# Modulation vectors as columns, merged weight loads and re-timed load issues in one fused transformer layer

## The chip, the cores and the metric

The kernel runs on all 8 cores of one Trainium2 chip, one sample of the batch on each core; the cores don't talk to each other. The metric is the device time in microseconds of the slowest core. The time before is the median of three runs. Engines are named as in the profile: PE is TensorE, PEld its weight loads, DVE is VectorE, ACT is ScalarE, POOL is GpSimd, SP is SyncE, which only issues DMAs here.

## The reference, cut to what matters

```python
# x (8, 4096, 1024), ctx (8, 256, 1024), c (8, 1024), c_ctx (1024,), one layer
sh1, sc1, g1, sh2, sc2, g2 = split(silu(c) @ w_ada + b_ada, 6)          # w_ada (1024, 6144)
csh1, csc1, ...            = split(silu(c_ctx) @ w_ada + b_ada, 6)
hx = rmsnorm(x, norm1_g) * (1 + sc1) + sh1
hc = rmsnorm(ctx, norm1_g) * (1 + csc1) + csh1
q, k, v, rq, rk, rv, rg, ga, gb = split(hx @ w_in)                       # w_in (1024, 6656)
o_na  = neighbourhood_attention(q, k, v, context k and v, relative bias)
o_ret = groupnorm(bidirectional_retention(rope(rq), rope(rk), rv)) * silu(rg)
x = x + g1 * ((sigmoid(ga) * (o_na @ w_pna) + sigmoid(gb) * (o_ret @ w_pret)) @ w_out)
h2 = rmsnorm(x, norm2_g) * (1 + sc2) + sh2
x = x + g2 * ((silu(a) * val) @ w_down)      # a, val = split(conv3(h2 @ w_up))
return rmsnorm(x, final_norm_g)
```

The change touches the first line (the parts sh1 and sc1 for sample and context), the loads of `w_in`, and the times at which several other loads are issued.

## The kernel before, in words

Each engine runs one long program with waits on semaphores; the order of work on every engine is written out by slots. There are four parts.

**The beginning** (`sp0`, `pool0`, `act0`, `pe0`, `dve0`). SP loads the constants, token tiles 0 to 2, then the first 2048 columns of `w_ada` (8 MB in f32) in four pieces `t_wa` of two rows of 128 each, then four more token tiles (`sp1_x`). PE transposes the tiles 0 to 2 (`pe1_xT`, line 964) and forms sh1 and sc1 as two rows: for each of the 8 row blocks k it takes `sc[:, k, :]` (silu of c and of c_ctx, 128 by 2) as stationary operand and streams four times 512 columns of `t_wa` (line 467: 8 times 4 matmuls in f32, which the trace shows as 64 records, two for each). ACT and DVE copy the four banks to the row tile `t_arow`, and 16 little matmuls, one per run of 128 columns, turn the rows into columns in PSUM (line 474; two rows of 128 as stationary, 2 columns moving). There are 16 such matmuls, again with two records each. DVE adds the bias (line 486) and forms the scale and shift columns (`mod_ok`), which ACT and DVE apply to the transposed tiles (`act1_hx` line 1111, `dve1_hx` line 1124). POOL meanwhile issues the seven loads of `w_in` with a cast to bf16, 512 columns each, in the order k, v, rk, r0, r1, q, rq (line 438). Only POOL's queue can cast; SP's loads run on another queue of the same 16 DMA engines.

**Stage 1** (`sp1`, `act1`, `pe1`, `dve1`, `pool1`). It loops over 244 slots and a tail of 17. A slot holds one group of input projection (`pe1_group`, 8 matmuls, lines 946 and 954), whose kind k, v, q, rq, rk, r0 or r1 picks its weight tile, and the attention, transposes and retention state updates placed beside it by tables: `x_at` says in which slot token tile m is transposed, `ad_slot` in which slot each of the 128 steps of the remaining four modulation vectors runs on DVE (`dve1_ad`, lines 1134 and 1137, with a load `t_war` of 128 KB each, three buffers, issued by `sp1_war` when the step three earlier has run). After eight steps PE sums over the partitions (`pe1_ad`, line 1002: two matmuls, four records, with 128 by 128 of the f32 accumulator as stationary and one column moving). In each slot SP goes through a fixed list: the load of token tile m + 2 (line 627), which waits until ACT has normalised the tile in that buffer (`a_xn`), the rope tables, the stores of rotated keys, values, modulated tokens (`hxT`, 1 MB once a band of 28 slots), queries, and last the `t_war` loads. At slot 18 SP loads the bias table `t_btab`. POOL issues, at each third slot from 30 to 207, one of 60 DRAM to DRAM casts of weights needed later (`pool1_wb`, line 1348).

**Stage 2** (gates, retention, projections) runs on PE alone as the bound, and shares SBUF with stage 1's buffers.

**The FFN** (`sp5`, `pe5`, `act5`, `dve5`, `pool5`) goes through 16 half passes q over 512 tokens, 11 steps F each, 16 matmuls of 512 columns per step (`pe5_up`, line 2088). `sp5_load` fetches the tokens of pass q + 1, `t_h2b`, as pass q starts, behind the 1.4 MB store `hT_lo`. POOL issues 8 loads with a cast for the second half of the FFN's weights: six of `t_wu` and two of `t_wd`, one at each step F from 11 to 18 (`pool5_wu`, lines 2238 and 2242). They are needed from q = 8, F = 88, on.

## Time and profile before

| what | value |
|---|---|
| time, median of three runs | 2445.0 us (2396.32 to 2552.09) |
| the profiled execution's own time | 2390.64 us |
| its span (core 5, the slowest) | 2389.1 us |
| spans of the eight cores | 2372.1 to 2389.1 us |
| granted TensorE clock over the span | 0.981 to 0.987 of full speed |
| instructions | 49325 |

The profile shows one execution, of the slowest core, and its time is its span plus 1.5 us around it. In the rows of the trace, times are microseconds from the span's start unless they say ns; "idle before" and the bracket at the end of a row say how long the engine stood still ahead of it and what it waited for. L467 is line 467 of the kernel. SPq is SP's queue of DMA issues.

### The profile page before, as it was taken

The numbers are of one execution on the slowest core, as the hardware profiler recorded it, in microseconds if no ns is written. First come the engines' busy times: TensorE is split into PE (matmuls) and PEld (weight loads), VectorE is DVE, ScalarE is ACT, GpSimd is POOL, SyncE is SP. The second block draws the span as 40 slices with busy tenths as digits, with TensorE's granted clock in tenths as the row PEclk, the third lists the DMA queues.
The fourth block names the chain that finished last, engine by engine and source line by source line (L and its number), as shares of the span: only waits on it lengthen the run. The fifth ranks groups of instructions, "written<-read, shape, count | busy, mean of one in ns | idle before, by whom it ended". The sixth has DMA issues, their size and how long they took to land.

```text
span 2389.1 us, 49325 instructions; the slowest of 8 cores (2372.1 to 2389.1 us)
## 1 busy us (share of the span) xinstructions
PE 2265.0 (95%) x15770; PEld 1293.0 (54%) x15770; DVE 1418.5 (59%) x2943; ACT 1084.7 (45%) x1658; POOL 987.0 (41%) x1582
## 2 busy tenths in 40 slices
PE   6888998998987999999999998989999999999998
PEld 2444544554555777777777774434444444444443
DVE  1367767776775455555555546767778445554462
ACT  3355655665666333333333334555656223432241
POOL 1133223322223665556556544534434334433433
PEclk9999999999997999999999999999999999999999
DMA  9987677777738444443443362996342312233112
GB/s 255 212 176 151 164 175 171 167 173 168 172 120 251 121 121 128 126 118 111 127 135 108 89 197 82 130 156 99 63 101 77 113 62 87 78 113 113 53 60 97
DMA packets 286460, 311.64 MB, mean 130 GB/s; under 512 B 108592, under 2 KB 236608, under 8 KB 284736
## 3 DMA queue, kind: packets, MB, share of 16 engines
q1 hardware_dynamic: 260624, 272.30, 40.0%
q0 software_dynamic: 25584, 36.18, 11.8%
q8 instruction: 133, 2.18, 0.4%
q14 instruction: 119, 0.97, 0.2%
HBM read 244.65 MB, written 112.47 MB: 149 GB/s over the span
## 4 chain that ended last, share of the span: by engine, by line
PE 83%; DMA 5%; DVE 3%; issue 3%; ACT 3%; SPq 2%; POOL 1%; DVEq 0%; ACTq 0%; POOLq 0%
PE psum_all L2088 24%; PE psum_all L2119 13%; PE psum_all L1652 9%; PE psum_all L954 9%; PE psum_all L1665 5%; PE psum_all L1715 5%; PE psum_all L1674 4%; PE psum_all L946 4%; DMA t_war<-w_ada 3%; PE psum_all L1661 2%; DMA t_h2b<-hx2T 2%; PE psum_all L467 1%; PE psum_all L1036 1%; DVE t_rtmp L1185 1%; DVE t_T L1208 1%
## 5 line engine op out<-in xcount | busy, mean ns | idle before, releaser
L2088 PE MATMUL psum_all<-t_h2b,t_wu 128*128 128x512 bf16 x2816 | 611.2, 380 | 7.8 <-DMA t_h2b<-hx2T 7.8
L2088 PEld LDWEIGHTS psum_all<-t_h2b,t_wu 128*128 128x128 bf16 x2816 | 275.7, 98 | 340.7 <-issue 10.2
L2140 ACT ACTIVATE t_ct<-psum_all,t_cv 128x512 f32<-128x512 f32 x352 | 271.5, 777 | 241.6 <-PE psum_all L2088 235.4
L2186 DVE SCALAR_TENSOR_TENSOR t_ct<-psum_all,t_cv,t_ct 128x512 f32<-128x512 f32 x352 | 259.9, 747 | 126.0 <-ACT t_ct L2140 126.0
L2193 DVE SCALAR_TENSOR_TENSOR t_ct<-psum_all,t_cv,t_ct 128x512 f32<-128x512 f32 x352 | 246.5, 742 | 0.0
L1652 PE MATMUL psum_all<-t_hx,t_wg 128*128 128x256 bf16 x1792 | 213.9, 273 | 0.0
L1772 ACT ACTIVATE t_th<-psum_all 128x512 f32<-128x512 f32 x128 | 76.4, 597 | 295.2 <-PE psum_all L1652 295.2
L1652 PEld LDWEIGHTS psum_all<-t_hx,t_wg 128*128 128x128 bf16 x1792 | 174.1, 98 | 25.6
L1872 DVE SCALAR_TENSOR_TENSOR t_m<-t_th,psum_all 128x512 f32<-128x512 f32 x128 | 87.9, 687 | 167.9 <-PE psum_all L1665 165.9
L785 ACT ACTIVATE t_PT<-t_T 128x512 bf16<-128x512 f32 (+1 forms) x192 | 114.5, 612 | 120.6 <-DVE t_T L1208 117.3
L2119 PE MATMUL psum_all<-t_wd,t_hTlo 128*128 128x512 bf16 x704 | 162.4, 379 | 0.0
L2119 PE MATMUL psum_all<-t_wd,t_hTB 128*128 128x512 bf16 x704 | 162.4, 379 | 0.0
L2271 POOL TENSOR_TENSOR t_hTA<-t_ct 128x512 bf16<-128x512 f32 (+1 forms) x88 | 96.0, 1091 | 156.3 <-ACT t_ct L2146 155.8
L2151 ACT ACTIVATE t_junk<-t_x 128x1024 bf16<-128x1024 f32 x32 | 33.8, 1056 | 269.5 <-POOL t_x L2293 269.5
L1957 POOL TENSOR_TENSOR t_mT<-t_m 128x256 bf16<-128x256 f32 x128 | 93.1, 727 | 149.2 <-DVE t_m L1872 149.2
L1295 POOL TENSOR_TENSOR t_qkr<-t_rtmp 128x256 bf16<-128x256 f32 x64 | 48.2, 753 | 255.7 <-DVE t_rtmp L1185 255.6
L1208 DVE TENSOR_TENSOR t_T<-psum_all,t_btab 128x256 f32<-128x256 f32 (+2 forms) x272 | 124.4, 511 | 31.4 <-PE psum_all L1036 18.6
L2293 POOL TENSOR_TENSOR t_x<-t_tmp,t_x1b 128x512 f32<-128x512 f32 x64 | 80.9, 1264 | 149.6 <-DVE t_tmp L2203 149.6
L954 PE MATMUL psum_all<-t_w1r,t_hx 128*128 128x512 bf16 x544 | 128.6, 380 | 4.5 <-DVE t_hx L1124 2.4
L1665 PE MATMUL psum_all<-t_oretT,t_wpr 128*128 128x256 bf16 x1024 | 132.7, 273 | 0.0
L1715 PE MATMUL psum_all<-t_wo,t_mT 128*128 128x512 bf16 x512 | 115.9, 379 | 3.6 <-DVE t_h L1892 3.6
L2146 ACT ACTIVATE t_ct<-t_ct 128x512 f32<-128x512 f32 (+1 forms) x176 | 109.3, 621 | 19.5 <-DVE t_ct L2193 19.5
(196 smaller groups left out, 3854.3 us busy)
## 6 DMA issues: line engine op xcount, KB each, us to landing
t_xt<-x SPq DMA_DIRECT2D x61, 512.0 KB, 5.3
t_war<-w_ada SPq DMA_DIRECT2D x128, 128.0 KB, 3.9
x<-t_x SPq DMA_DIRECT2D x32, 512.0 KB, 3.9
t_h2b<-hx2T SPq DMA_DIRECT2D x16, 1024.0 KB, 12.2
t_x1b<-x SPq DMA_DIRECT2D x32, 512.0 KB, 4.4
y<-t_x SPq DMA_DIRECT2D x32, 512.0 KB, 2.9
t_hTlo<-hT_lo SPq DMA_DIRECT2D x8, 1408.0 KB, 9.8
hT_lo<-t_hTA SPq DMA_DIRECT2D x6, 1408.0 KB, 13.7
```

The source lines that it names most:

```text
L785: w.e.activation(PT_all[:, u % 4, c0:c1], src, AF.Exp).then_inc(S1["a_P"].sem, 1)
L954: i = w.e.matmul(pb[:, :], tok, w1[kind][:, ko, :], start=(ko == 0), stop=(ko == 7))
L1208: i = w.e.tensor_tensor(Tv[:, :, ra - r0:rb - r0, :], Sv[:, :, ra - r0:rb - r0, :], btab[:, tt // 3, e0:e0 + rb - ra, e:8:2, :].rearrange( ...
L1652: i = w.e.matmul(pb[:, half * 256:(half + 1) * 256], wg[:, k, half * 1024 + fc * 128:half * 1024 + (fc + 1) * 128], hb[:, k, :], start=(k ...
L1665: i = w.e.matmul(pb[:, 256:512], wpr[:, k, fsl], oretT[:, B % 2, k, :], start=(k == 0), stop=(k == 7))
L1715: k = w.e.matmul(pb[:, :], mT[:, B % 2, fc, col2(i)], wo[:, fc, nh * 512:(nh + 1) * 512], start=(fc == 0), stop=(fc == 7))
L2088: i = w.e.matmul(banks[RB[(N2 + u) % 6]][:, 0:FB], wu[:, k, part * 1408 + fp * 128:part * 1408 + (fp + 1) * 128], h2b_r[q % 2][:, k, :], s ...
L2119: i = w.e.matmul(banks[4 + nh][:, :], src, wd[:, fp, nh * 512:(nh + 1) * 512], start=(fp == 0), stop=(fp == 21))
L2140: w.e.activation(ct_all[:, F % 3, part, 0:FB], banks[RB[(N2 + u) % 6]][:, 0:FB], AF.Identity, scale=cw[:, fch, 2:3], bias=cbias[:, fch:fch ...
L2146: w.e.activation(ct_all[:, F % 3, 0, lo:FB + 2], ct_all[:, F % 3, 0, lo:FB + 2], AF.Silu).then_inc(S5["a_si"].sem, 1)
L2186: w.e.scalar_tensor_tensor(ct[:, 1:FB + 1], pu[:, 0:FB], cw[:, fch, 1:2], ct[:, 1:FB + 1], ALU.mult, ALU.add).then_inc(S5["v_c1"].sem, 1)
L2193: w.e.scalar_tensor_tensor(ct[:, 2:FB + 2], pu[:, 0:FB], cw[:, fch, 0:1], ct[:, 2:FB + 2], ALU.mult, ALU.add).then_inc(S5["v_c2"].sem, 1)
```

## The change

It has five parts.

1. The first two modulation vectors are formed as columns directly. For each block k and each of the 16 column blocks n, PE takes the 128 by 128 block of `t_wa` as stationary operand and streams the two columns of `sc`, summing over k in one PSUM bank. That is 128 matmuls in f32. The row tile, its four copies and the 16 transposing matmuls go.
2. The seven loads of `w_in` become four: k with v, then rk with r0 and r1, then q, then rq. Each group waits for the whole piece it lies in. The tiles lie elsewhere in SBUF, and so POOL's `pool2_kz` now also waits for the last projection group.
3. The first three token tiles of stage 1 (3 to 5) come one slot earlier; ACT applies the modulation to tiles 1 and 4 instead of 1, 3 and 5, DVE to the others. For tiles 6 to 10, ACT's sum of squares comes four slots ahead of use instead of seven, POOL's root three instead of five.
4. SP issues the `t_war` loads near the start of its slot instead of at its end, and the loads of token tiles 13 on two slots later, when nothing has to be waited for. The table `t_btab` is loaded in two halves with a semaphore each.
5. The 60 casts on POOL's queue run from slot 66 to 209, five in twelve slots, instead of from 30 on at each third one. The FFN's 8 loads are issued at F = 14, 23, 32, up to 77, instead of 11 to 18.

```diff
@@ -257,7 +257,10 @@
     O_T = O_K1 + 5120 + 2048 + 20 * 1040 + 2080
 
     T = region(0)
-    w1 = {kind: T("t_w1" + kind, [128, 8, 512], BF16) for kind in ("r1", "k", "v", "q", "rq", "rk", "r0")}
+    w1rq = T("t_w1rq", [128, 8, 512], BF16)
+    w1kv = T("t_w1kv", [128, 8, 1024], BF16)
+    w1q = T("t_w1q", [128, 8, 512], BF16)
+    w1r = T("t_w1r", [128, 8, 1536], BF16)
     hx_all = T("t_hx", [128, 2, 8 * 512], BF16)
     xt_all = T("t_xt", [128, 2, 1024], F32)
     war = T("t_war", [128, 3, 256], F32)
@@ -288,7 +291,6 @@
     qring = [qring0, qring1]
 
     wa = [region(O_WPN)("t_wa0", [128, 2, 2048], F32), region(O_BTAB)("t_wa1", [128, 6, 2048], F32)]
-    arow = region(O_WG + 8192)("t_arow", [2, 2048], F32)
     xh = [nc.alloc_sbuf_tensor_at("t_xh%d" % i, [128, 1024], F32, offset=o) for i, o in enumerate(
         (BASE + O_K1, BASE + O_T, BASE + O_T + 4096))]
     sc = C("cc").rearrange("p (k t) -> p k t", t=2)
@@ -365,15 +367,15 @@
         return [Ev(nc.alloc_semaphore("%s%d" % (name, i))) for i in range(n)]
 
 
-    S0 = sems("cst_ld gbc_st c_set c_silu ident_bf ada_pe row_v row_a p_col mod_ok "
+    S0 = sems("cst_ld gbc_st c_set c_silu ident_bf a_hx p_col mod_ok "
               "v_ad p_ad v_gc")
     wa_ld = slots("wa_ld", 4)
-    S0["a_hx"] = S0["row_a"].after(2)
-    w1_ld = {kind: Ev(nc.alloc_semaphore("w1_ld_" + kind)) for kind in ("k", "v", "rk", "r0", "r1", "q", "rq")}
+    w1_ld = {kind: Ev(nc.alloc_semaphore("w1_ld_" + kind)) for kind in ("kv", "r", "q", "rq")}
     war_ld = slots("war_ld", 3)
 
-    S1 = sems("btab_ld xy_ld oT_st p_ip a_ip v_ip g_qk p_S v_T a_P p_PV p_ot a_ot a_z v_z p_sf a_sf s0_st sf_st")
+    S1 = sems("xy_ld oT_st p_ip a_ip v_ip g_qk p_S v_T a_P p_PV p_ot a_ot a_z v_z p_sf a_sf s0_st sf_st")
     x_ld = slots("x_ld", 5)
+    btab_ld = slots("btab_ld", 2)
     rope_ld = slots("rope_ld", 2)
     hx_st = slots("hx_st", 2)
     kr_st = slots("kr_st", 2)
@@ -398,7 +400,7 @@
 
 
     for one, n_one, two in (("p_xt", 34, "p_up"), ("p_qt", 32, "p_dn"), ("a_ss", 34, "a_c0"), ("a_xn", 34, "a_si"),
-                            ("a_qT", 32, "a_sq2"), ("v_hx", 31, "v_c1"), ("v_sf", 70, "v_c2"), ("v_rec", 64, "v_gd"), ("v_on", 64, "v_y"),
+                            ("a_qT", 32, "a_sq2"), ("v_hx", 32, "v_c1"), ("v_sf", 70, "v_c2"), ("v_rec", 64, "v_gd"), ("v_on", 64, "v_y"),
                             ("g_ms1", 34, "g_ms2"), ("g_rs1", 34, "g_rstd2"), ("g_kzf", 35, "g_x2")):
         S1[one] = Ev(nc.alloc_semaphore(one + "_then_" + two))
         S5[two] = S1[one].after(n_one)
@@ -411,7 +413,8 @@
     ssA, rtA, rsA = smalls[:, 56:90], smalls[:, 90:124], smalls[:, 124:158]
 
 
-    W1COL = {"q": 0, "k": 512, "v": 1024, "rq": 1536, "rk": 2048, "r0": 2560, "r1": 3072}
+    W1OF = {"q": ("q", w1q, 0), "k": ("kv", w1kv, 0), "v": ("kv", w1kv, 512), "rq": ("rq", w1rq, 0),
+            "rk": ("r", w1r, 0), "r0": ("r", w1r, 512), "r1": ("r", w1r, 1024)}
 
     def wada(k):
         return wa[0][:, k, :] if k < 2 else wa[1][:, k - 2, :]
@@ -433,10 +436,9 @@
         w.wait_ge(S0["c_set"], 1)
         for m in range(3):
             pool1_rs(w, m)
-        for kind in ("k", "v", "rk", "r0", "r1", "q", "rq"):
-            c0 = W1COL[kind]
-            w.e.dma_start(out=w1[kind][:, :, :], in_=w_in_d[:, c0:c0 + 512].rearrange("(k p) n -> p k n", p=128)
-                          ).then_inc(w1_ld[kind].sem, 16)
+        for piece, dst, c0, n in (("kv", w1kv, 512, 1024), ("r", w1r, 2048, 1536), ("q", w1q, 0, 512), ("rq", w1rq, 1536, 512)):
+            w.e.dma_start(out=dst[:, :, :], in_=w_in_d[:, c0:c0 + n].rearrange("(k p) n -> p k n", p=128)
+                          ).then_inc(w1_ld[piece].sem, 16)
         for m in range(3, 6):
             pool1_rs(w, m)
 
@@ -449,9 +451,6 @@
             act1_xn(w, m)
         act1_sq(w, 3)
         act1_xn(w, 3)
-        for c in (1, 3):
-            w.wait_ge(S0["ada_pe"], c + 1)
-            w.e.copy(arow[:, c * 512:(c + 1) * 512], banks[c][0:2, :]).then_inc(S0["row_a"].sem, 1)
         act1_hx(w, 1)
         act1_sq(w, 4)
 
@@ -463,15 +462,9 @@
         w.wait_ge(S0["c_silu"], 1)
         for k in range(8):
             w.wait_ge(wa_ld[k // 2], 16)
-            for c in range(4):
-                i = w.e.matmul(banks[c][0:2, :], sc[:, k, :], wada(k)[:, c * 512:(c + 1) * 512],
-                               start=(k == 0), stop=(k == 7))
-                if k == 7:
-                    i.then_inc(S0["ada_pe"].sem, 1)
-        for c in range(4):
-            w.wait_ge(S0["row_a" if c % 2 else "row_v"], c // 2 + 1)
-            for n in range(4 * c, 4 * c + 4):
-                i = w.e.matmul(pcol[:, n, :], arow[:, n * 128:(n + 1) * 128], C("ident")[0:2, 0:2], start=True, stop=True)
+            for n in range(16):
+                i = w.e.matmul(pcol[:, n, :], wada(k)[:, n * 128:(n + 1) * 128], sc[:, k, :],
+                               start=(k == 0 and n == 0), stop=(k == 7), skip_group_check=True)
         i.then_inc(S0["p_col"].sem, 1)
 
     def dve0(w):
@@ -479,9 +472,6 @@
         w.e.tensor_copy(identb[:, :], C("ident")).then_inc(S0["ident_bf"].sem, 1)
         w.e.tensor_copy(identp[:, :].rearrange("p (g q r) -> p g r q", g=2, r=4),
                         C("ident").rearrange("p (g r q) -> p g r q", g=2, r=4)).then_inc(S0["ident_bf"].sem, 1)
-        for c in (0, 2):
-            w.wait_ge(S0["ada_pe"], c + 1)
-            w.e.tensor_copy(arow[:, c * 512:(c + 1) * 512], banks[c][0:2, :]).then_inc(S0["row_v"].sem, 1)
         w.wait_ge(S0["p_col"], 1)
         w.e.tensor_tensor(modcol, pcol, C("bada", 0, 16).unsqueeze(2).broadcast_to([128, 16, 2]), ALU.add
                           ).then_inc(S0["mod_ok"].sem, 1)
@@ -548,7 +538,7 @@
     x_at, q_at, o_at = {}, {}, {}
     for m in range(3, 34):
         n_, i_ = divmod(m - 2, 4)
-        x_at[i_ if n_ == 0 else 25 + 4 * i_ if n_ == 1 else slot0(n_ - 1) + 7 * i_] = m
+        x_at[i_ - 1 if n_ == 0 else 25 + 4 * i_ if n_ == 1 else slot0(n_ - 1) + 7 * i_] = m
     for t in range(32):
         q_at[slot0(t // 4) + (17, 20, 26, 29)[t % 4]] = t
     for s_, qt in end_of_qt.items():
@@ -605,7 +595,7 @@
 
     xt_of = [0, 1, 2, 3, 4, 0, 1] + [(m - 7) % 2 for m in range(7, 34)]
 
-    ACT_HX = (1, 3, 5)
+    ACT_HX = (1, 4)
 
     def hx_done(w, m):
         w.wait_ge(S1["v_hx"], m + 1 - sum(a <= m for a in ACT_HX))
@@ -724,17 +714,21 @@
                 w.wait_ge(S0["v_gc"], 18)
                 w.e.dma_start(out=gbc_d[:, :].rearrange("o (i p) -> (o i) p", p=128), in_=aacc[0:16, 0:128]
                               ).then_inc(S0["gbc_st"].sem, 16)
-            m = x_at.get(s + 1, 0)
-            if 5 <= m < 32:
-                sp1_x(w, m + 2)
             if s == 42:
                 for n in range(3):
                     sp1_war(w, n)
+            for n in ad_slot.get(s - 1, ()):
+                if n + 3 < 128:
+                    sp1_war(w, n + 3)
+            if 5 <= x_at.get(s + 1, 0) < 11:
+                sp1_x(w, x_at[s + 1] + 2)
+            if 11 <= x_at.get(s - 1, 0) < 32:
+                sp1_x(w, x_at[s - 1] + 2)
             if s == 18:
-                w.wait_ge(S0["row_v"], 2)
-                w.wait_ge(S0["row_a"], 2)
-                w.e.dma_start(out=btab[:, :, :, :, :].rearrange("p t e h q -> p (t e h q)"), in_=rpbg_d[:, :]
-                              ).then_inc(S1["btab_ld"].sem, 16)
+                w.wait_ge(S0["p_col"], 1)
+                for ct in range(2):
+                    w.e.dma_start(out=btab[:, ct, :, :, :].rearrange("p e h q -> p (e h q)"),
+                                  in_=rpbg_d[:, ct * NE * 128:(ct + 1) * NE * 128]).then_inc(btab_ld[ct].sem, 16)
             kind, n, t = groups[s - 2] if 2 <= s < NS + 2 else (None, 0, 0)
             if kind == "rk" and n < 8 and t + 2 < 32:
                 sp1_rope(w, t + 2)
@@ -755,10 +749,6 @@
                 sp1_oT(w, o_at[s - 2] // 4)
             if s - 2 in s_at and s_at[s - 2] % 2 == 1:
                 sp1_sf(w, s_at[s - 2] // 2)
-            for n in ad_slot.get(s - 1, ()):
-                if n + 3 < 128:
-                    sp1_war(w, n + 3)
-
 
     def act1_sq(w, m):
         w.wait_ge(x_ld[xt_of[m]], 16 * x_nth(m))
@@ -871,12 +861,14 @@
             if s - 1 in s_at and s_at[s - 1] % 2 == 1:
                 act1_sf(w, s_at[s - 1] // 2)
             if s < 2:
-                act1_xn(w, x_at[s + 2])
+                act1_xn(w, s + 4)
             if s + 1 in x_at and x_at[s + 1] >= 6:
                 act1_xn(w, x_at[s + 1])
             if s == 0:
                 act1_sq(w, 5)
-            if s + 7 in x_at:
+            if s + 4 in x_at and x_at[s + 4] < 11:
+                act1_sq(w, x_at[s + 4])
+            if s + 7 in x_at and x_at[s + 7] >= 11:
                 act1_sq(w, x_at[s + 7])
             if 0 <= s - TAB < 4:
                 act2_tab(w, s - TAB)
@@ -937,13 +929,14 @@
         B = 0 if n == 8 else n + 1
         hx = hx_r[B % 2]
         pb = banks[ring_bank(("g", s))]
-        w.wait_ge(w1_ld[kind], 16)
+        piece, w1, c0 = W1OF[kind]
+        w.wait_ge(w1_ld[piece], 16)
         hx_done(w, 1 if n == 8 else 4 * n + 5)
         pe1_free(w, ("g", s))
         if kind in ("k", "q"):
             ntok = 256 if n == 8 else 512
             for ko in range(8):
-                i = w.e.matmul(pb[:, 0:ntok], w1[kind][:, ko, t * 128:(t + 1) * 128], hx[:, ko, 0:ntok], start=(ko == 0), stop=(ko == 7))
+                i = w.e.matmul(pb[:, 0:ntok], w1[:, ko, c0 + t * 128:c0 + (t + 1) * 128], hx[:, ko, 0:ntok], start=(ko == 0), stop=(ko == 7))
         else:
             i_ = t % 4
             for ko in range(8):
@@ -951,7 +944,7 @@
                     tok = hx[:, ko, i_ * 128:(i_ + 1) * 128]
                 else:
                     tok = hx[:, ko, i_ // 2 * 256 + i_ % 2:i_ // 2 * 256 + 256:2]
-                i = w.e.matmul(pb[:, :], tok, w1[kind][:, ko, :],
+                i = w.e.matmul(pb[:, :], tok, w1[:, ko, c0:c0 + 512],
                                start=(ko == 0), stop=(ko == 7))
         i.then_inc(S1["p_ip"].sem, 1)
 
@@ -1192,7 +1185,7 @@
         n, tt, kind, g, first, last = pairs[p]
         if kind == "c":
             return
-        w.wait_ge(S1["btab_ld"], 16)
+        w.wait_ge(btab_ld[tt // 3], 16)
         w.wait_ge(S1["s0_st"], 16)
         for e in range(2):
             u = 2 * p + e
@@ -1351,13 +1344,15 @@
         for s in range(NSLOT):
             if s < NS:
                 pool1_qk(w, s)
-            if s % 3 == 0 and 30 <= s < 30 + 180:
-                pool1_wb(w, s // 3 - 10)
+            if 66 <= s < 210 and (s - 66) * 5 % 12 < 5:
+                pool1_wb(w, (s - 66) * 5 // 12)
             if s >= NS:
                 pool1_join(w, s - NS)
             if s + 1 in s_at and s_at[s + 1] % 2 == 0:
                 pool1_kzf(w, s_at[s + 1] // 2)
-            if s + 5 in x_at:
+            if s + 3 in x_at and 6 <= x_at[s + 3] < 11:
+                pool1_rs(w, x_at[s + 3])
+            if s + 5 in x_at and x_at[s + 5] >= 11:
                 pool1_rs(w, x_at[s + 5])
 
     def C2(name):
@@ -1924,6 +1919,7 @@
 
     def pool2_kz(w, j):
         K2_ok(w, j)
+        w.wait_ge(S1["p_ip"], NS)
         w.wait_ge(S2["p_st"], 2 * j)
         w.e.tensor_tensor(Kz[:, :].rearrange("p (h d) -> p h d", h=4),
                           K2(j).rearrange("p (h d) -> p h d", h=4),
@@ -2319,8 +2315,8 @@
             pool5_h(w, F)
             if F < 4:
                 pool5_drain(w, F)
-            if 11 <= F < 19:
-                pool5_wu(w, F - 11)
+            if 14 <= F < 86 and F % 9 == 5:
+                pool5_wu(w, F // 9 - 1)
             q = F // 11
             if F % 11 == 10 and q > NB5:
                 pool5_out(w, q - NB5 - 1)
```

## Rows read from the trace of the kernel before

**Rows 1.** The page: busy time of each engine

```profile
PE 2265.0 (95%) x15770; PEld 1293.0 (54%) x15770; DVE 1418.5 (59%) x2943; ACT 1084.7 (45%) x1658; POOL 987.0 (41%) x1582
```

**Rows 2.** Busy time by stretch: stretch, length, engines, clock, DMA share, GB/s

```profile
110.00:725.00 615.00, 552.38 (x5304) 300.62 (x5303) 437.74 (x1077) 371.39 (x613) 183.87 (x278) 0.97 0.71 167
...
1600.00:2389.00 789.00, 780.18 (x3615) 353.53 (x3613) 459.68 (x651) 323.68 (x481) 317.63 (x672) 1.00 0.32 87
```

**Rows 3.** The timeline of the beginning: start, length, engine, line, operation

```profile
2.92 3.06 SPq L425 DMA_DIRECT2D t_wa<-w_ada  x4
...
17.75 0.88 POOL L438 DMA_DIRECT2D t_w1v<-w_in  x1
...
19.00 30.06 PE L467 MATMUL psum_all<-t_wa,sb_cst 128*2 128x512 f32 x64
...
20.66 0.13 PEld L467 LDWEIGHTS psum_all<-t_wa,sb_cst 128*2 128x2 f32 x1 [0.72 <-issue]
...
25.29 0.09 PEld L467 LDWEIGHTS psum_all<-t_wa,sb_cst 128*2 128x2 f32 x1 [0.34 <-issue]
...
48.98 4.97 PE L474 MATMUL psum_all<-sb_cst,t_arow 2*128 2x2 f32 x32
...
57.76 3.57 PE L946 MATMUL psum_all<-t_hx,t_w1k 128*128 128x256 bf16 x16 [3.81 <-ACT t_hx L1111]
```

**Rows 4.** Time from issue to landing: the four t_wa, then t_w1v

```profile
DMA to landing us min/median/max: 13.8/23.3/34.9
...
t_w1v<-w_in POOLq DMA_DIRECT2D x1, 1024.0 KB, 39.5
```

**Rows 5.** The two DMA queues from 25 to 30 us: packets, MB, share

```profile
q1 hardware_dynamic: 153, 1.24, 77.8%
q0 software_dynamic: 155, 0.16, 24.2%
```

**Rows 6.** Busy time by stretch, as in Rows 2, around line 474's records

```profile
49.00:51.00 2.00, 2.00 (x19) 2.00 (x19) 0.00 (x0) 0.58 (x1) 0.00 (x0) 1.00 1.03 177
52.00:53.00 1.00, 1.00 (x7) 1.00 (x6) 0.00 (x0) 0.00 (x0) 0.00 (x0) 0.50 1.15 145
```

**Rows 7.** Small f32 products: core 3's chain; line 1002, durations in ns

```profile
48.36 3.67 PE psum_all L474 x32
...
L1002 PEld LDWEIGHTS psum_all<-sb_smalls,t_aacc x64: 186/192/338, 198.8 to 698.7; 128*128 128x128 f32 x64
```

**Rows 8.** Waits of stage 1: us in total, times, longest; then DVE's

```profile
ACT t_xn L766 <- DMA t_xt<-x: 5.8, 3, 4.1
...
SPq L164 <- ACT t_xn L771: 54.2, 12, 6.8
...
PE psum_all L1002 <- DVE t_aacc L1137: 7.3, 2, 6.5
...
  DMA t_war<-w_ada: 33.3, 13
```

**Rows 9.** The timeline from 380 to 405 us

```profile
382.78 0.39 SPq L639 DMA_DIRECT2D hxT<-t_hx  x1
...
386.99 0.40 SPq L696 DMA_DIRECT2D t_war<-w_ada  x1
...
404.28 0.48 DVE L1137 SCALAR_TENSOR_TENSOR t_aacc<-t_war,sb_cst,t_aacc 128x256 f32<-128x256 f32 x1 [6.95 <-DMA t_war<-w_ada]
```

**Rows 10.** POOL's casts: issue times of the first kind; their queue, 215 to 325 us

```profile
L1348 POOL DMA_DIRECT2D wgb<-w_in x24: 517/580/636, 125.8 to 314.7; - x24
...
q0 software_dynamic: 2079, 4.20, 29.7%
```

**Rows 11.** The FFN's start: PE's wait, the load it waits for, the stretch after

```profile
PE psum_all L2088 <- DMA t_h2b<-hx2T: 7.8, 1, 7.8
...
t_h2b<-hx2T SPq DMA_DIRECT2D x1, 1024.0 KB, 40.5
...
1580.00:1590.00 10.00, 9.13 (x36) 3.87 (x37) 3.48 (x5) 2.86 (x4) 0.37 (x2) 0.81 1.05 124
```

## The prediction

> **What bounds the kernel now.** I read the page first: PE is busy for 95% of the span [rows 1]. The stretches say where it isn't. From 1600 us to the end PE stands still for 9 of 789 us [rows 2], so what is saved ahead of that stretch arrives at the end in full. The idle time lies in three places: the beginning, stage 1 (615 - 552.4 = 62.6 us of idle PE between 110 and 725 us, clock 0.97, DMA share 0.71 [rows 2]) and one gap of 7.8 us in the FFN [rows 11]. The change works on all three, so I cost each by itself and add.
>
> At the beginning the chain is PE's. It runs line 467 from 19.0 us for 30.06 us, then line 474 for 4.97 us to 53.95, and the first projection group starts at 57.76, behind ACT's modulation [rows 3]. The last piece of `t_wa` is no later: the four are issued from 2.92 to 5.98 us, the slowest takes 34.9 us, so it lands at about 40 us [rows 3, 4].
>
> **Part 1, the modulation vectors as columns.** Removed: 30.06 + 4.97 us of PE and four copies. Added: 128 f32 matmuls, each of which the trace will show as two records, as it does for 467 and 474, so 256 records. What does one cost? The nearest rows are line 474's 32 records, which have the same 128 stationary columns and the same 2 moving ones but 2 rows instead of 128. On core 3 they take 3.67 us, 0.115 us each [rows 7]. Line 1002 has the full 128 by 128 in f32 and one moving column; its weight load takes 192 ns, which is 474's size, and 338 ns at worst [rows 7]. So the row count costs nothing, but the clock does. On core 5 the same 32 records take 4.97 us [rows 3], because the granted clock falls from 1.00 to 0.50 while they run [rows 6]. With 0.115 us up to about 51.2 us (20 records), the other 12 share some 2.5 us: 0.21 us each; twice the fast value would be 0.23. I take 0.22.
>
> Which level will they run at? The stream of 467 starts with weight loads 0.85 us apart (0.72 idle + 0.13) and goes on at 0.43 us (0.34 + 0.09) [rows 3]: PE starts at 1.2 GHz and gets 2.4 GHz only after some microseconds of 512 column streams. The 2 column products follow that stream on core 5, and it loses the clock among them although PE shows no gap [rows 6]. After the change nothing but 24 transposes comes ahead of the products, so nothing raises the clock, and what I see says that they wouldn't hold it. At 1.2 GHz: 256 x 0.22 = 56.3 us, from 19.0 to 75.3. At 2.4 GHz: 29.4 us by count, but then the last 64 records wait for the last piece of `t_wa`.
>
> From the last product to the first group is what it was from 53.95 to 57.76, 3.8 us [rows 3]. So the group starts at 75.3 + 3.8 = 79.1 against 57.76: **+21.3 us**. Bounds: at 0.23 us +24; with all products at full clock, see the first rival, -6 to 0.
>
> The Trainium skill ("TensorE: Matmul & The Clock Gate", LDWEIGHTS (loading the stationary operand)) gives a weight load as columns divided by 1.2 GHz whatever the rows, with no term for the granted clock. By that, an estimate for 256 loads of 128 columns is 27.3 us at either level. The rows bear out the rows-don't-matter part and, with core 5 against core 3, not the second: the measurement decides.
>
> **Part 2, w_in in four loads.** `t_w1v` is issued at 17.75 us and lands 39.5 us later, at 57.3 [rows 3, 4]. K and v together move the same bytes, so k's group gets its weights at about 56 to 58 us instead of before. With a start at 79.1 that is hidden behind the products, and so are rk, r0 and r1 together. Cost 0. If the cover goes (fast products), it is the next thing late and sets the start. There is a second effect: from 25 to 30 us the two queues move 153 and 155 packets, one for one, with 77.8% of the time for the 8 KB packets of `t_wa` [rows 5]: 0.41 against 0.125 us each. Rows of 1024 columns double the small ones to 0.25 at most, q0's share grows to 38%, and the rest of `t_wa` from 20 us on takes 20 x 0.78 / 0.62 = 25 us: landing near 45 instead of 40. Hidden too.
>
> The skill ("DMA: Bandwidth & Descriptors", Queues, rings and completion order) says that a DMA engine goes round its queues by packets. The trace agrees, with the counts above; that rule is what speaks against big pieces beside an urgent load. A share by bytes would leave `t_wa` at 40 us.
>
> **Part 3, tiles 3 to 5 a slot earlier, later squares.** Between start and the fifth group both orders hold two DVE modulations and one of ACT (or the reverse) in sequence: 0. For tiles 6 to 10 ACT waits 5.8 us for token loads [rows 8]; three slots more of lead cover them. With no casts before slot 66 (24 of them start from 125.8 us at three slots each, (314.7 - 125.8) / 69 = 2.74 us a slot, so slot 66 is near 224 us [rows 10]), q0 leaves that stretch. **-4 us**; bounds -10 and 0.
>
> **Part 4, SP's order.** DVE stands still 33.3 us for `t_war` in 13 waits, and some of it reaches PE: 7.3 us at line 1002 [rows 8], and more where the attention waits for DVE's additions queued behind. The timeline shows why one comes late: issued at 386.99, four us behind the 1 MB store `hxT` at 382.78 on the same queue, and awaited at 404.28 [rows 9]. The new place puts one such load ahead of that store and of the slot's small stores. SP also no longer stands 54.2 us between 215 and 460 us for ACT's normalised tile [rows 8]. Against it: the 60 casts now have 144 slots instead of 180, so their 29.7% of the DMA time [rows 10] becomes 37% where they run, and the small stores that other engines wait for go behind `t_war`. Half of DVE's waiting, some 16 us, may reach PE; of that I take **-6 us**; bounds -16 (all of it) and +8 (the denser casts win). The two halves of `t_btab`: 0, since its users come a band later. `pool2_kz` waits for a group that ends about as POOL arrives, and its user comes later still: 0.
>
> **Part 5, the FFN's loads.** The 8 loads are issued within 8 steps, and the token load of pass 2 among them takes 40.5 us; PE waits 7.8 us [rows 11]. Then it works at clock 0.81 for the next 10 us, which costs 10 x 0.19 = 1.9 us more [rows 11]. Spread over nine steps each, every token load meets one of them at most. Behind this PE has no idle time [rows 2], so it passes to the end: **-9.5 us**; bounds -10 and -6. The last load goes out 11 steps, a whole pass, ahead of its use. A token load in the thick of the eight took 40.5 us [rows 11], one large load alone should take less; I take this as enough.
>
> **Sum.** 21.3 + 0 - 4 - 6 - 9.5 = +1.8 us on the profiled 2390.64: 2392.4, a ratio of 1.0008. The runs shown go from 2396.3 to 2552.1 and their median is 2.3% above the profiled execution, which the rows don't explain. At that level the ratio gives 2445 x 1.0008 = **2447 us**. A set that falls nearer the profiled level gives 2392, and I keep this in the range.
>
> **Rivals.**
>
> *The products run at 2.4 GHz.* For it: 128 full rows may count for more than the 2 rows of 474, and the page cited above has no clock in its figure. Against: core 5's fall in mid-stretch. Then products of the last piece end at 45 + 64 x 0.115 = 52.4, the group could start at 56.2, and k with v lands at 56 to 58: start -1. Sum -1 - 4 - 6 - 9.5 = -20.5: 2370 profiled, 2424 as median.
>
> *The same, and stage 1 loses most of its waits:* start -6, early slots -10, `t_war` -16, FFN -10: -42, 2349 and 2402.
>
> *Slower.* The products cost 24 us, and the casts, five in twelve slots, hold up SP's FIFO at each band's `hxT`: `t_war` lands later than its three buffers cover. It decides once DVE's 33.3 us of waiting grow instead of shrinking; at +8 on PE, with nothing gained early: 24 + 8 - 9.5 = +22.5: 2413 and 2468.
>
> *The spreading doesn't do what it says:* the small loads were never what delayed SP and `t_war`, since the stores of its own queue do. Then parts 3 and 4 give 0: 21.3 - 9.5 = +11.8, 2402 and 2457.
>
> **Chances.** Forecast (within about 10 us of it) 0.45, fast products 0.2, fast products with all waits gone 0.05, spreading without effect 0.15, slower 0.12, others 0.03. The 8 in 10 range reaches from the profiled level of the fast products, 2368, to just above the slower case, 2472. A measurement of this kernel can tell a change of about 2%, 48 us, from none: no case reaches it by its own sum, so within 2% gets 0.87; faster 0.05 for the second rival with more; slower 0.08 for the third with a start worse than computed.
>
> **What would show it.** PE's products at the new line: 256 records, mean spacing near 0.22 us and clock 0.50 (right) or 0.115 (wrong); the first group's start near 79 us and its releaser ACT's modulation, not a DMA; DVE's wait for `t_war` under 33.3 us; no wait of PE for `t_h2b`; casts from slot 66. The prediction is wrong if the weight load of 128 rows keeps the clock up, or if the clock is already up when the products start.

## The result, and the profile after

In four runs each the changed kernel took 2442.3 us (2438.1 to 2445.8) and the kernel before 2421.8 (2396.3 to 2552.1). The ratio is **1.0186, 95% interval 1.0152 to 1.0221**: 1.9% slower, about 45 us, where the prediction's sum gave +1.8 us. (The ratios, and the table below, leave out executions in which one die ran slower than the other, so this ratio isn't the quotient of the two medians, and e8, whose profile is of such an execution, has no row.) The profiled execution took 2445.78 us beside 2390.64.

Where it went is read by cutting each core's span at four events of PE: the first projection group, the last one (end of stage 1), the first up projection of the FFN and the last down projection. Means of the eight cores, in us, worked out from PE's timeline; 9 to 10 us that follow PE's last matmul are not in it. The experiments are in the same table, since it decides most of them. The last two columns are means of eight cores too: DVE's wait for `t_war` and ACT's for the state store `sf` in stage 1.

```
                         first  stage   middle   FFN   t_war   sf
                         group    1                     wait  wait
before                    56.3  645.6   731.9  938.6    29.6   7.7
after                     77.7  660.1   732.2  949.4    33.2  25.6
e1  rows back             59.3  658.0   731.5  940.0    29.2  21.7
e2  before + columns      77.8  642.6   731.5  938.3    27.7   5.5
e3  FFN loads back        77.6  657.3   731.5  941.0    28.2  23.7
e4  before, FFN step 4    56.1  647.9   732.1  939.1    31.1   7.5
e5  SyncE's order back    77.8  655.2   730.9  931.6    42.7   2.8
e6  casts back            77.7  643.9   731.4  934.8    16.6  23.0
e7  before, 12 pieces     56.2  641.5   731.3  929.1    26.8   6.2
e9  dense casts early     77.6  659.3   731.1  933.9    24.1  32.2
e10 12 pieces, 3 in 10    56.4  643.5   731.0  929.2    30.7   6.0
e11 and later tokens      56.4  635.2   731.5  928.7    16.3   6.3
e12 burst ahead           79.7  654.9   731.2  940.4    25.7  22.7
```

The first two rows differ by +21.4, +14.5, +0.3 and +10.8 us. The prediction had +21.3, -10 (parts 3 and 4), 0 and -9.5. The beginning came as worked out; the other two terms have the wrong sign.

Each row is one execution, so the rows also show how far executions of the same code differ. The changed kernel, e1, e3 and e12 have the same stage 1: 654.9 to 660.1 us, with 25.7 to 33.2 us of waiting for `t_war`. The kernel before, e2, e4 and e7 have 641.5 to 647.9 and 26.8 to 31.1. So stage 1 has grown by more than that scatter, and a difference of 5 us in it, or of a few us in the wait for `t_war`, shows nothing.

**The beginning.** The timeline of core 6 (start, length, engine, line), which answers to [rows 3]:

```profile
2.92 2.83 SPq L428 DMA_DIRECT2D t_wa<-w_ada  x4
...
19.66 54.72 PE L466 MATMUL psum_all<-sb_cst,t_wa 128*128 128x2 f32 x256
78.18 1.87 PE L939 MATMUL psum_all<-t_hx,t_w1kv 128*128 128x256 bf16 x8 [3.80 <-ACT t_hx L1104]
...
90.64 2.53 PE L939 MATMUL psum_all<-t_hx,t_w1kv 128*128 128x512 bf16 x11 [2.14 <-DVE t_hx L1117]
```

256 records in 54.7 us are 0.214 us each, forecast 0.22. ACT's modulation releases the first group, no DMA does. Landing of the four `t_wa`, then the queues from 25 to 30 us, which answer to [rows 4, 5]:

```profile
DMA to landing us min/median/max: 14.9/25.6/39.0
```

```profile
q1 hardware_dynamic: 127, 1.04, 64.5%
q0 software_dynamic: 127, 0.26, 35.3%
```

The two queues still go packet for packet (127 and 127), and the small ones now take 80 us (16 DMA engines for 5 us) x 0.353 / 127 = 0.22 us instead of 0.125. The last `t_wa` came at about 44 us, forecast 45: hidden.

**Stage 1.** The stretches (as in [rows 2]) of core 6, and its waits: us in total, times, longest. These answer to [rows 8]:

```profile
136.00:735.00 599.00, 536.89 (x5109) 288.98 (x5108) 420.82 (x1033) 357.88 (x591) 172.16 (x264) 0.97 0.71 162
1620.00:2444.00 824.00, 783.77 (x3618) 354.36 (x3616) 460.59 (x652) 324.44 (x481) 323.09 (x678) 0.98 0.44 91
```

```profile
PE psum_all L957 <- ACT t_xn L761: 8.0, 4, 4.5
PE psum_all L985 <- ACT t_vrs L800: 7.8, 2, 4.2
...
PE psum_all L1024 <- DVE t_T L1201: 7.2, 7, 4.8
...
PE psum_all L1029 <- ACT t_PT L775: 4.7, 7, 2.8
PE psum_all L1060 <- ACT t_PT L775: 4.1, 3, 3.4
...
DVE t_aacc L1130 <- DMA t_war<-w_ada: 27.6, 13, 5.0
DVE t_aacc L1127 <- DMA t_war<-w_ada: 6.9, 1, 6.9
...
ACT t_Sfb L825 <- DMA sf<-t_Sfb: 22.7, 9, 5.1
...
SPq L164 <- ACT t_xn L761: 23.3, 4, 8.2
```

The two windows of stage 1 don't hold the same work, so their busy times aren't compared. The second stretch is: from 1620 us on PE stands still for 40 us, against 9 in [rows 2], and 30.6 of them are one wait, shown below.

DVE's wait for `t_war` is 34.5 us here (33.3 before), so SyncE's new order didn't shorten it, although SyncE now stands 23 us for the normalised tile instead of 54. What is new is ACT's 22.7 us for its own state store, and PE behind ACT (`t_vrs`, `t_PT`): 25 us on the mean of the cores, 7 before. ACT's wait for token loads, 5.1 us on the mean before, is gone.

**The FFN.** PE's longest wait after stage 1, the load it waits for, and the timeline where PE goes on; these answer to [rows 11]:

```profile
PE psum_all L2084 <- DMA t_wd<-w_down: 30.6, 1, 30.6
```

```profile
L2238 POOL DMA_DIRECT2D t_wd<-w_down x2: 1404/1404/1404, 1733.4 to 1765.5; - x2
...
DMA to landing us min/median/max: 45.5/51.7/57.8
```

```profile
1823.60 26.77 PE L2084 MATMUL psum_all<-t_h2b,t_wu 128*128 128x512 bf16 x110 [30.65 <-DMA t_wd<-w_down]
```

No wait for `t_h2b` is left but 1.7 us on core 0, as forecast, but a larger one stands in its place: the last weight load is issued at 1765.5, lands 57.8 us later, and PE has wanted it since 1793. The eight cores wait 18.1, 19.9, 6.5, 8.3, 13.7, 18.3, 30.6 and 28.6 us.

### The profile page after: what moved, and what is told of

Read it like the earlier page. It is cut to its first block, busy times and chain, and to the rows that moved or that the text cites. A ratio compares the mean times of both kernels' runs of the same rounds, so it can differ in the third digit from the quotient of the medians.

```text
span 2444.2 us, 49632 instructions; the slowest of 8 cores (2413.9 to 2444.2 us)
## 1 busy us (share of the span) xinstructions
PE 2291.3 (94%) x15930; PEld 1337.5 (55%) x15930; DVE 1420.3 (58%) x2949; ACT 1080.7 (44%) x1648; POOL 983.9 (40%) x1579
## 4 chain that ended last, share of the span: by engine, by line
PE 84%; DVE 5%; DMA 3%; issue 3%; ACT 2%; another core or an unknown queue 1%; SPq 1%; POOL 1%; DVEq 0%; ACTq 0%; POOLq 0%
PE psum_all L2084 25%; PE psum_all L2115 12%; PE psum_all L1647 9%; PE psum_all L947 8%; PE psum_all L1669 5%; PE psum_all L1660 5%; PE psum_all L1710 5%; PE psum_all L939 4%; DMA sf<-t_Sfb 2%; PE psum_all L1656 2%; PE psum_all L466 2%; DVE t_hx L1117 1%; PE psum_all L1029 1%; DVE t_rtmp L1178 1%
## 5 line engine op out<-in xcount | busy, mean ns | idle before, releaser
L2084 PE MATMUL psum_all<-t_h2b,t_wu 128*128 128x512 bf16 x2816 | 613.0, 380 | 30.6 <-DMA t_wd<-w_down 30.6
L947 PE MATMUL psum_all<-t_w1r,t_hx 128*128 128x512 bf16 x816 | 192.4, 380 | 10.3 <-DVE t_rtmp L1178 7.8
L1647 PEld LDWEIGHTS psum_all<-t_hx,t_wg 128*128 128x128 bf16 x1792 | 174.1, 98 | 25.6
L947 PEld LDWEIGHTS psum_all<-t_w1r,t_hx 128*128 128x128 bf16 x816 | 72.8, 98 | 92.6 <-issue 13.2
```

The costliest lines, as they stand in the source:

```text
L947: i = w.e.matmul(pb[:, :], tok, w1[:, ko, c0:c0 + 512], start=(ko == 0), stop=(ko == 7))
L1647: i = w.e.matmul(pb[:, half * 256:(half + 1) * 256], wg[:, k, half * 1024 + fc * 128:half * 1024 + (fc + 1) * 128], hb[:, k, :], start=(k ...
L2084: i = w.e.matmul(banks[RB[(N2 + u) % 6]][:, 0:FB], wu[:, k, part * 1408 + fp * 128:part * 1408 + (fp + 1) * 128], h2b_r[q % 2][:, k, :], s ...
```

## The experiments

Runs of one group were made together on one chip (numbers 15, 10 and 5) and share the runs of the kernel before; the ratio is always to those. The changed kernel itself was not run again beside them.

**First group: the parts one by one** (before 2394.5 us, median of 19 runs).

e1, the changed kernel with rows and transposing products again (part 1 undone):

```
-            for n in range(16):
-                i = w.e.matmul(pcol[:, n, :], wada(k)[...], sc[:, k, :], ...)
+            for c in range(4):
+                i = w.e.matmul(banks[c][0:2, :], sc[:, k, :], wada(k)[...], ...)
+        (row copies, 16 products with ident)
```

> The changed kernel with the modulation vectors formed as rows again, all else as changed. Theory (the 128 column products run at 1.2 GHz and set the start): the first projection group starts at 56 to 59 us instead of 77 to 78, and 19 to 21 us less in all, about 2422 us on the level at which the changed kernel takes 2442. Rival (the merged load of k and v is what would be late, so the rows' time is only hidden differently): the group waits for that load, starts near 62 or later, and 15 us or less come back. A second rival: a start 20 us earlier is lost again in stage 1's waits, so that the total moves by under 8 us.

Measured 2412.1 us, ratio 1.0080 (1.0049 to 1.0111). The first group starts at 59.3 instead of 77.7: 18.4 us, as the theory has it. The ratios differ by more, about 25 us; most of the rest is shorter waiting for `t_wd` (0 to 14.8 us per core). One row shows the 3 us between 56.3 and 59.3 in the table. PE now waits for the last `t_wa`, since the columns no longer cover it; that the bigger packets of `t_w1kv` make it late is argued from the packet counts above (core 6):

```profile
45.30 9.90 PE L471 MATMUL psum_all<-t_wa,sb_cst 128*2 128x512 f32 x16 [3.23 <-DMA t_wa<-w_ada]
```

e2, part 1 alone on the kernel before (the same edit, the other way).

> The kernel before with part 1 alone: columns by 128 products, loads and orders as before. Theory: start at 77 to 79 us, clock 0.50 in the products or no rise in it, total +20 us (ratio 1.008 to 1.010), since nothing later has slack to take it up. Rival (stage 1 is limited by loads that go on meanwhile): the 20 us of head start for the loads of w_in shorten stage 1, total +12 us or less.

2408.4 us, ratio 1.0069 (1.0044 to 1.0095), +17 us where 20 were expected; 21.5 us later at the first group. Stage 1 has no loss here, so its 14.5 us come from parts 2 to 4 or the casts of part 5.

e3, the changed kernel with the FFN's eight loads at steps 11 to 18.

```
-            if 14 <= F < 86 and F % 9 == 5:
-                pool5_wu(w, F // 9 - 1)
+            if 11 <= F < 19:
+                pool5_wu(w, F - 11)
```

> The changed kernel with the FFN's eight loads at F = 11 to 18 again. Theory (the last load of w_down goes out too late): PE's wait of 8 to 31 us for it goes, the wait for the token load of pass 2 comes back with 6 to 9 us, and the total falls by the difference on the slowest core, 15 to 25 us. Rival (the cores of a pair now run in step and the memory is slow for all of them, whatever the order): the FFN's first half stays long, some other DMA wait of 10 us or more stands in it, and the total falls by under 8 us.

2425.1 us, ratio 1.0136 (1.0102 to 1.0170): some 12 us under the changed kernel, not 15 to 25. The wait for `t_wd` is gone, the one for `t_h2b` is back on its slowest core:

```profile
PE psum_all L2084 <- DMA t_h2b<-hx2T: 11.7, 2, 8.3
```

Against the changed kernel's execution the spreading cost 8.4 us (949.4 against 941.0), though it removed what it should. But e1, e5, e6, e9 and e12 have the same spread loads and an FFN of 931.6 to 940.4 us, so this price is not a fixed one; see what stays open.

e4, the kernel before with its eight loads every fourth step from 13 to 41.

> The kernel before with the FFN's eight loads at F = 13, 17, 21, up to 41, four steps apart. Theory (the spreading is sound, only its end was too late): no wait of PE for the token load of pass 2, none for w_down, which has 47 steps of lead, total -8 to -10 us (ratio 0.996). Rival (any spreading lays a large load beside each later token load and moves the wait): PE waits 4 us or more for token loads of passes 3 to 5, total within 3 us of before.

2391.0 us, ratio 0.9997 (0.9983 to 1.0011): the rival. PE's wait only moves to a later pass:

```profile
1601.73 1.41 POOL L2242 DMA_DIRECT2D t_wd<-w_down  x1
...
1616.46 1.40 POOL L2242 DMA_DIRECT2D t_wd<-w_down  x1 [0.85 <-issue]
...
1621.58 6.58 SPq L2023 DMA_DIRECT2D t_h2b<-hx2T  x1
...
1661.81 3.57 PE L2088 MATMUL psum_all<-t_h2b,t_wu 128*128 128x512 bf16 x8 [7.46 <-DMA t_h2b<-hx2T]
```

The `t_h2b` load that comes late is the one issued while both 2816 KB loads of `t_wd` are under way (they land after 32.3 and 51.4 us). The six smaller `t_wu` loads had been passed without a wait.

**Second group: which part of stage 1, which load, which clock** (before 2386.8 us, 13 runs).

e5, the changed kernel with `sp1_war` at the end of the slot and `sp1_x(x_at[s + 1] + 2)` for all tiles again.

> The changed kernel with SyncE's order of before in stage 1: the t_war loads again at the end of a slot behind the slot's stores, and all token loads one slot ahead. All else as changed. In the runs so far stage 1 (first projection group to the last) took 658 to 660 us with parts 2 to 4 in and 643 to 646 without. Theory A (the order does it: t_war in front of the stores makes the state stores and with them ScalarE's copies late, which PE sees as waits for t_vrs and t_PT): stage 1 falls by 10 to 14 us to 646 to 650, PE's waits for ScalarE's t_vrs and t_PT fall from 25 us together to under 10, the run comes out 10 to 14 us under the changed kernel. Theory B (the denser casts do it, five in twelve slots): stage 1 stays within 3 us of 660. Theory C (the earlier token tiles and squares displace work on ScalarE): it stays too.

2418.4 us, ratio 1.0111 (1.0081 to 1.0141). Theory A holds by its signs and not by its size: the store's wait falls from 25.6 to 2.8 us and PE's for `t_vrs` and `t_PT` from 25.0 to 10.2, but `t_war`'s grows from 33.2 to 42.7, and PE waits 24.4 us for DVE's `t_T` (5.0 in the changed kernel). Stage 1 takes 655.2 us, inside what the changed order itself shows (654.9 to 660.1), not 646 to 650: the order trades one wait for another. The ratio falls by 0.0075, some 18 us, and the table puts that in the FFN (931.6 against 949.4), which the edit doesn't touch.

e6, the changed kernel with the casts of before.

```
-            if 66 <= s < 210 and (s - 66) * 5 % 12 < 5:
-                pool1_wb(w, (s - 66) * 5 // 12)
+            if s % 3 == 0 and 30 <= s < 30 + 180:
+                pool1_wb(w, s // 3 - 10)
```

> The changed kernel with the 60 weight casts where they were, one in every third slot from slot 30. All else as changed. Theory B (casts at five in twelve slots fill the DMA engines and hold the small stores): stage 1 falls by 10 us or more to under 650, the waits for the state store shrink. Theory A (SyncE's order): within 3 us of 660, or longer by some us, since the casts now meet the first bands' loads again.

2408.3 us, ratio 1.0084 (1.0058 to 1.0110). Stage 1 643.9 us: 16 us back (11 from the fastest with the dense casts). The rest, as in e5, is in the FFN. The densest stretch shows how. Core 3, from 250 to 600 us: queue, packets, MB, share of the DMA engines, then loads with their median time to landing. Before, after, e6:

```profile
q1 hardware_dynamic: 52827, 47.77, 49.0%
q0 software_dynamic: 3664, 12.03, 24.6%
...
t_war<-w_ada SPq DMA_DIRECT2D x88, 128.0 KB, 4.5
...
sf<-t_Sfb SPq DMA_DIRECT2D x17, 256.0 KB, 6.0
```

```profile
q1 hardware_dynamic: 51400, 46.28, 47.4%
q0 software_dynamic: 4986, 14.03, 31.6%
...
t_war<-w_ada SPq DMA_DIRECT2D x82, 128.0 KB, 5.1
...
sf<-t_Sfb SPq DMA_DIRECT2D x18, 256.0 KB, 8.0
```

```profile
q1 hardware_dynamic: 54283, 49.13, 51.0%
q0 software_dynamic: 3808, 12.00, 24.9%
...
t_war<-w_ada SPq DMA_DIRECT2D x85, 128.0 KB, 4.7
sf<-t_Sfb SPq DMA_DIRECT2D x18, 256.0 KB, 6.7
```

With seven points more of casts the loads and stores of SyncE's queue take longer (5.1 against 4.7 us, 8.0 against 6.7). SyncE issues them in a fixed order, so delays can pass from one to the next; `t_war`'s wait grows from 16.6 us to between 25.7 and 33.2.

e7, the kernel before with `t_wd` in six pieces, 12 loads, every fifth step.

```
+            k0, k1 = ((0, 8), (8, 15), (15, 22))[n % 3]
+            w.e.dma_start(out=wd[:, k0:k1, sl], in_=rows_k(w_down_d[k0 * 128:k1 * 128, sl]))
...
+            if 13 <= F < 73 and (F - 13) % 5 == 0:
```

> The kernel before with the FFN's loads spread to one in 5 steps from step 13 (13, 18, ... 68) and the two 2816 KB loads of t_wd cut into six of 896 to 1024 KB, so 12 loads of at most 1 MB about 26 us apart, the last issued 20 steps (some 105 us) ahead of its use. Theory 1 (the wait goes with the two t_wd loads, each of which takes the DMA engines for 30 to 60 us beside a small urgent load): PE's wait for t_h2b (6 to 9.5 us per core) and for t_wd are both gone, the FFN takes 930 to 933 us instead of 939, ratio 0.996 to 0.998. Theory 2 (any load at all beside t_h2b costs the same, since one large load is enough): the waits stay at 5 us or more, moved to another pass, ratio 1.000.

2380.7 us, ratio 0.9971 (0.9958 to 0.9984). Theory 1: no core waits for `t_h2b` or `t_wd`, and the FFN takes 929.1 us instead of 938.6, all of the 9.5 that the prediction had put on it. The edit changes size and spacing together; e4, with large loads four steps apart, is what speaks for the size. The pieces land in 8.1 to 21.4 us (core 0):

```profile
L2243 POOL DMA_DIRECT2D t_wd<-w_down x6: 937/1022/1027, 1611.8 to 1699.9; - x6
...
DMA to landing us min/median/max: 8.1/14.5/21.4
```

e8, the changed kernel with a bf16 matmul of 512 columns after every second product.

> The changed kernel with 64 matmuls more among the 128 products: after every second product one bf16 matmul of 512 columns, whose result nobody reads. PE has more work, 64 x 0.213 us = 13.6 us at full clock or 27.3 us at half. Theory 1 (the products run at half clock because nothing that comes ahead of them or among them raises it): the granted clock rises to 1.00 within some microseconds of the start, the two records of a product go from 0.43 us to 0.23 us, the products end at 60 to 68 us instead of 75.1, the first group starts at 64 to 72 instead of 78, and the run comes out 6 to 14 us under the changed kernel. Theory 2 (0.214 us is what a full 128 x 128 f32 stationary operand takes at any clock): the record spacing stays at 0.21 us, the products end at 54.7 + 13.6 + 19.7 = 88 us or later, and the run is 10 us or more longer.

Ratio 1.0188 (1.0158 to 1.0218), first group at 93.0 us, 15 us later than in the changed kernel: the clock did not rise. (The ratio is no larger than the changed kernel's because the waits for `t_wd` are shorter here, 2 to 5 us on cores 0 to 3.) The weight loads say so: 324 ns on the mean, as in the changed kernel (333), where line 1002's take 192 [rows 7].

```profile
L466 PEld LDWEIGHTS psum_all<-sb_cst,t_wa 128*128 128x128 f32 x243 | 61.0, 324 | 5.4
```

That alone doesn't tell a low clock from a load that always takes so long; e12 does. (The row is of core 0, from 22 to 88 us.)

**Third group** (before 2397.6 us, 19 runs).

e9, the changed kernel with its dense casts from slot 30 to 173.

> The changed kernel with its 60 casts as dense as it has them (five in twelve slots) but from slot 30 to 173 instead of 66 to 209. With the casts one in three slots from slot 30 stage 1 took 643.9 us, in the changed kernel about 660. By the transposes of the token tiles, the band without casts was 6 us shorter and each of the five bands with the dense casts 4 to 5 us longer than in the kernel before. Theory 1 (density: what a cast takes beside the small loads and stores grows faster than in proportion): the four bands from slot 30 on each take 3 to 5 us more than with one in three, the two after slot 174 each 5 to 8 us less, stage 1 647 to 656. Theory 2 (place: the late bands, in which the attention runs beside, stand casts worse than the early ones): the early bands take as long as with one in three, stage 1 is 640 or less.

2419.1 us, ratio 1.0117 (1.0073 to 1.0162). By the mean times of the transposes of every fourth token tile (5, 9, 13, ... 33, counted from 0; the second stretch, between tiles 9 and 13, has 24 slots, the later ones 28):

```
before   66 142 210 288 367 445 520 605
after    87 160 222 301 384 467 546 635
e6       87 161 228 306 385 466 540 622
e9       87 162 233 314 398 481 565 641
```

Against e6 the stretches from 161 us on take +4, +3, +5, +2 and +10 us, and the last, with no casts left, 6 less. The changed kernel's own row says the same: -5 us where it has no casts (62 against 67), then +1 (66 on, with about as many casts as e6), +4, +2, +5, +7. So density costs in early and late stretches alike, and theory 2 falls. The cost isn't even, though. It is largest in the last dense stretch of each kernel, wherever that lies (the stretch that costs +10 in e9 costs +5 in the changed kernel); why isn't shown. Stage 1, at 659.3 us, was 3 us above what I allowed.

e10, e7 with the casts three in ten slots from slot 24.

> The kernel before with the FFN's loads in 12 pieces of at most 1 MB, one in five steps (0.9971 by itself), and the 60 casts three in ten slots from slot 24 to 223 instead of one in three from 30 to 209. Theory 1 (density decides, and the cost is steeper than in proportion): stage 1 falls by 1 to 5 us from 641 to 646, ratio 0.994 to 0.997. Theory 2 (one in three is sparse enough already): no change beside the 12 pieces, ratio 0.997. If the last bands suffer from the casts that now reach them: 0.998 or more.

2381.0 us, ratio 0.9951 (0.9927 to 0.9975). The interval overlaps e7's; stage 1 (643.5 against 641.5) and `t_war`'s wait (30.7 against 26.8) don't fall. Theory 2: one in three is sparse enough.

e11, e10 with the token loads of tile 13 and on two slots later.

```
-            m = x_at.get(s + 1, 0)
-            if 5 <= m < 32:
-                sp1_x(w, m + 2)
+            if 5 <= x_at.get(s + 1, 0) < 11:
+                sp1_x(w, x_at[s + 1] + 2)
+            if 11 <= x_at.get(s - 1, 0) < 32:
+                sp1_x(w, x_at[s - 1] + 2)
```

> The same kernel with the token loads of tiles 13 and on issued two slots later, as the changed kernel does, so that SyncE doesn't stand about 50 to 110 us for ScalarE's normalised tile with the t_war loads and stores queued behind. The t_war loads stay at the end of the slot. Theory 1 (that wait of SyncE holds t_war): DVE's wait for t_war falls from 30 us to under 22, stage 1 falls by 2 to 5 us more, ratio 0.992 to 0.995. Theory 2 (t_war's lateness is that of the stores ahead of it, and the token loads now come late for ScalarE): DVE's wait stays, ScalarE's wait for token loads grows from 5 us, ratio as without it or worse.

**2371.2 us, ratio 0.9910 (0.9880 to 0.9940)**: 0.9% faster than the kernel before, and better than the ratio I allowed (0.992 to 0.995). Stage 1 falls by 8.3 us against e10, more than I expected, and DVE's wait for `t_war` from 30.7 to 16.3. SyncE's and DVE's waits, slowest core of e10, then of e11:

```profile
SPq L164 <- ACT t_xn L771: 120.4, 25, 10.5
...
DVE t_aacc L1137 <- DMA t_war<-w_ada: 26.7, 14, 6.0
```

```profile
SPq L164 <- ACT t_xn L772: 26.7, 6, 10.5
...
DVE t_aacc L1138 <- DMA t_war<-w_ada: 17.2, 8, 5.3
```

e12, the changed kernel with 20 bf16 matmuls of 512 columns ahead of the products.

```
+        for _ in range(20):
+            w.e.matmul(banks[0][:, :], identb[:, :], (identb, 4 times), start=True, stop=True)
```

> The changed kernel with 20 bf16 matmuls of 512 columns, whose result nobody reads, ahead of the first product, where PE would otherwise start the products at about 19.3 us. Measured so far: the products' records come 0.214 us apart, and with one such matmul after every second product the period of 1.09 us is what half clock gives (0.43 + 4 x 0.166). Theory 1 (clock): the burst runs 0.43 us apart at first and 0.21 us apart at its end, so it takes 6 to 8.5 us; the products after it begin at 0.115 us a record and fall back to 0.214 after some microseconds, as line 474's records did on one core of the kernel before; first group at 80 to 85 us. Theory 2 (a full f32 stationary operand takes 0.214 us at any clock): 0.214 from the first record on, first group at 84 to 87. Theory 3 (the products hold the clock once they have it): 0.115 throughout, the products wait for the last piece of t_wa and end near 57, first group at 60 to 62.

Theory 1, on all eight cores; the time is of a single execution, 2427.7 us, and has no interval. Core 3: the timeline, the stretches, and the weight loads from 19 to 28 and from 34 to 50 us.

```profile
19.41 6.52 PE L464 MATMUL psum_all<-sb_identb 128*128 128x512 bf16 x20
25.76 50.42 PE L469 MATMUL psum_all<-sb_cst,t_wa 128*128 128x2 f32 x256
79.98 1.87 PE L942 MATMUL psum_all<-t_hx,t_w1kv 128*128 128x256 bf16 x8 [3.79 <-ACT t_hx L1107]
```

```profile
25.00:30.00 5.00, 5.00 (x44) 4.63 (x41) 0.00 (x0) 0.00 (x0) 0.00 (x0) 1.00 1.02 270
30.00:35.00 5.00, 5.00 (x27) 5.00 (x26) 0.00 (x0) 0.00 (x0) 0.00 (x0) 0.53 1.04 267
35.00:40.00 5.00, 5.00 (x26) 5.00 (x25) 0.00 (x0) 0.00 (x0) 0.00 (x0) 0.50 1.02 281
```

```profile
L469 PEld LDWEIGHTS psum_all<-sb_cst,t_wa 128*128 128x128 f32 x22 | 2.6, 192 | 0.1
...
L469 PEld LDWEIGHTS psum_all<-sb_cst,t_wa 128*128 128x128 f32 x77 | 16.5, 333 | 0.0
```

44 records in five microseconds at clock 1.00, 0.114 us each; 25 to 27 at 0.50; the weight load 192 ns, then 333, with the full 128 rows in both. PE had run 512 column streams just before 25 us and had no pause after. So the clock makes the 0.214 us, and the products don't keep the full one even when it is handed to them. The first group came at 79.7 us on the mean, 2 us later than without the burst.

## Why the prediction was right and wrong

**The number, luck.** The forecast of 2447 us lies 5 us from the measured 2442.3, by two errors that cancel. The base of 2445 was some 47 us too high (2442.3 / 1.0186 = 2398, and the other two low runs of the kernel before are 2396.3 and 2398.6), and the change of +1.8 was some 43 us too small. The forecast ratio was 1.0008, the measured one is 1.0186, and the sign of parts 4 and 5 was wrong. The rival "slower" (+22.5 us, chance 0.12) is the nearest to what happened.

**Part 1, right** in count, record (0.214 for 0.22 us), clock and releaser: +21.4 for +21.3. (Both are differences: the products took 54.7 us, not 56.3, and the start was at 77.7, not 79.1, where the kernel before starts at 56.3 on the mean and not at core 5's 57.76.) What decided it was that line 474's records on two cores, one at each clock, were taken as the nearest rows, and the level chosen by what ran ahead. e12 is the test. The Trainium skill ("TensorE: Matmul & The Clock Gate", LDWEIGHTS (loading the stationary operand)) has a load cost columns divided by 1.2 GHz. By that, an estimate for 128 columns is 107 ns. The records of 0.114 us at full clock agree with it; those at half clock, 0.2 us and more, don't.

One sign I named did not appear as written: the stretches of the changed kernel show granted clock 1.00 from 20 to 75 us, not 0.50. The spacing shows the lower clock all the same (by stretches of single cores): the changed kernel has 95 records in the 20 us from 20 to 40 with the column at 1.00, and e12 has 95 or 96 in the 20 us from 40 to 60 with the column at 0.50. e1 too has 1.00 from 20 to 25 us with only 8 of the 512 column records in it on its slowest core, against 13 from 25 to 30. The column seems to stand at 1.00 until it first changes, so at the beginning of these programs the spacing tells the clock, the column doesn't.

**Part 2, right**: the queues share packet for packet, the last `t_wa` at 44 us, hidden; 3 us where it isn't (e1). The Trainium skill ("DMA: Bandwidth & Descriptors", Queues, rings and completion order) has the engines go round their queues by packets; 127 and 127 agree.

**Part 3, right in sign, and part 4, wrong.** Together the two miss by 24.5 us (-10 for +14.5), and tile 13 parts them. From the first group to its transpose (unrounded, 209.6 and 222.4 us in the table of e9) the kernel before takes 209.6 - 56.3 = 153.3 us, the changed one 222.4 - 77.7 = 144.7: 8.6 us gained, where part 3 has -4 with bounds -10 and 0. With the casts of before (e6) 2.7 of them are left, so most of the gain is the absence of casts. From there on the changed kernel loses 23.1 us, where part 4 has -6. The failing step is the sentence "Half of DVE's waiting, some 16 us, may reach PE; of that I take -6 us; bounds -16 (all of it) and +8 (the denser casts win)". Three things were in that one number, and each had its own size. With the casts of before, the changed order does halve `t_war`'s wait (16.6 us, e6), so the reading of [rows 9] was sound. But ACT waits longer for its stores (23.0 us against 7.7), and stage 1 stands where it was: 643.9 against 642.6 in e2. The denser casts, which I had computed as 37% instead of 29.7% of the DMA time and then left inside a bound of 8, cost 16 us (11 to 16 by the scatter of the table). The third rival had the mechanism (casts hold up SyncE's queue, `t_war` later) and half the size. Its own sign, a longer wait for `t_war` than before, is not clear: 25.7 to 33.2 us against 26.8 to 31.1. What did grow is ACT's wait for the state store. The benefit that I credited to loading `t_war` first lies in the later token loads: e11 adds them alone to e10, with the old order, 16.3 us of waiting for `t_war` and 6.3 for the store, 8 us gained. That `t_war` ahead of the stores is what makes these late is argued from e6 and e11, which differ in more than that; it wasn't run by itself.

**Part 5, wrong by 20.3 us.** The failing step: "The last load goes out 11 steps, a whole pass, ahead of its use. A token load in the thick of the eight took 40.5 us, one large load alone should take less; I take this as enough." The eleven steps are POOL's, 32.1 / 9 x 11 = 39 us, and PE is ahead of POOL: it asked 27.5 us after the issue. And the load isn't a token load of 1024 KB but 2816 KB. At best it takes 23 to 33 us (e5, e9), in the changed kernel 28 to 58. The size stood in the code, and two rows of the kernel before would have warned. A `t_wu` load issued between 1502 and 1510 us took 15.7 us, by which an estimate for the large one is 15.7 x 2816 / 1024 = 43 us, against a lead of 27. And the two `t_wd` loads themselves, issued at 1527 and 1532 us, took 88.2 us on the mean among the eight (core 5, like the other row):

```profile
t_wu<-w_up POOLq DMA_DIRECT2D x1, 1024.0 KB, 15.7
...
t_wd<-w_down POOLq DMA_DIRECT2D x2, 2816.0 KB, 88.2
```

The first half of the term, that PE's 7.8 us and the low clock behind them can be had, was right and even exact: e7 has 9.5 us of it. The cause was mis-stated, though: not eight loads close together but the two large ones under way together (e4). Nine steps apart, as in the changed kernel, they no longer hold up a token load.

**What stays open.** Why `t_wd` took up to 58 us in the changed kernel and 23 to 35 in e5, e6 and e9, whose FFN is the same. Six executions have this FFN, and it takes 949.4 us in the changed kernel's and 940.0 (e1), 931.6 (e5), 934.8 (e6), 933.9 (e9) and 940.4 (e12) in the others, against 938.6 in the kernel before. So the spreading that cost 10.8 us in the result gained up to 7.0 elsewhere; some core waits for `t_wd` in every one of them (up to 4.4 us in e5, 30.6 in the changed kernel). This isn't a matter of the profiled execution alone: e9 has a beginning and a stage 1 as long as the changed kernel's, and its four runs, 2417.6 to 2420.4 us, give a ratio of 1.0117 against 1.0186. The experiments ran on chips 15, 10 and 5, and on which chip the result was measured isn't known, so a difference between chips is an untested rival.

A second rival is the distance of neighbouring cores (0 and 1, 2 and 3, ...), whose waits are alike (18.1 and 19.9, 6.5 and 8.3, 13.7 and 18.3, 30.6 and 28.6 us). In the changed kernel two neighbours enter the FFN 1.0 to 4.1 us apart, in e5 6.4 to 11.2; waits over 10 us occur only at distances under 4 us, but not at all of those (cores 0 and 1 of e12: 2.0 us apart, 3.7 and 0 us of waiting). The Trainium skill ("HBM Reference", Specifications (TRN2)) has the two cores of a pair share the memory's bandwidth, which would fit; no run here sets the distance, so it isn't shown.

## What to carry to other kernels

Count the clock of small products by what runs just ahead of and among them: two-column products on full weight loads cost twice as much at half clock, and they don't hold the full one. When loads are spread out to relieve an urgent one, work out for the largest and last of them its own landing time against its lead, and cut the large one rather than delay it. Where one engine issues loads and stores in a fixed order, look for what makes it stand before reordering them, and give denser background traffic a price of its own in every stretch that it runs in. And compare a forecast by its ratio, since a base that is off can make a wrong change look right.

## Unexpected on the hardware

A matmul of 512 bf16 columns after every second product did not raise the clock in 70 us of unbroken work (e8), while 20 of them in a row ahead of the products did, after which the products lost it again (e12). And the casts' price is steeper than their number. In a stretch of 24 slots, none instead of 8 saves 5 us (62 against 67), and in the last one of 28 slots none instead of 9.3 saves 6 (e9 against e6). The next 2.3 casts in 28 slots cost 4 to 5 us on the mean, over four stretches of the changed kernel and four of e9. Three in ten instead of one in three gives nothing (e10).
